# Eight background casts of cached keys and values moved to later units of a two-layer hybrid decoder step

## The diff under test

Each of the first layer's eight casts is tied to another unit. Before, they stood at the value and gate projections (`r1`) of chunks 0 to 7 of half A. After, four stand at the transposes that end chunks 1, 3, 5 and 7 (`r5`), and four at the first half of each head's state products (`rv1` with half 0). In `ORDER` the eight places were 235, 241, 252, 262, 272, 282, 294 and 305; they become 263, 283, 306, 326, 336, 345, 354 and 364. What is cast, by whom and in which order stays the same.

```diff
@@ -505,7 +505,7 @@
     at = {}
     spots = {("T", 0): [i for i, u in enumerate(ORDER) if u[0] == "f" and u[1] == 0 and u[2] in (3, 4, 5, 6, 7)],
              ("T", 1): [i for i, u in enumerate(ORDER) if u[0] == "f" and u[1] == 2 and u[2] in (3, 4, 5, 6, 7)],
-             ("CK", 0): [i for i, u in enumerate(ORDER) if u[0] == "r1" and u[1] == 0 and u[2] == "A" and u[3] < 8],
+             ("CK", 0): [i for i, u in enumerate(ORDER) if u[:3] == ("r5", 0, "A") and u[3] in (1, 3, 5, 7) or u[:2] == ("rv1", 0) and u[3] == 0],
              ("CK", 1): [i for i, u in enumerate(ORDER) if u[0] == "f" and u[1] == 3]}
     for (k, l), where in spots.items():
         js = range(5) if k == "T" else [b for b in range(16) if from_cast(("CK", l, b))]
```

## The program it belongs to

```python
def trunk_layer(x, pos, conv_buf, ret_s, mem_k, mem_v, ...):
    x = x + 0.5 * swiglu(rmsnorm(x, g_ffn1), w1a, w3a, w2a)
    proj = rmsnorm(x, g_mix) @ w_in
    c_a, c_g, r_q, r_k, r_v, r_g = jnp.split(proj, cuts, axis=-1)
    conv_out, new_buf = conv_mixer(c_a, c_g, conv_buf, ...)     # GLU, depthwise conv (31), LayerNorm, swish
    ret_out, new_s = retention_mixer(r_q, r_k, r_v, r_g, pos, ret_s, ret_gn_g)   # chunks of 128 positions
    x = x + jnp.concatenate([conv_out, ret_out], axis=-1) @ w_out
    x = x + cross_attn(rmsnorm(x, g_ca), mem_k, mem_v, w_cq, w_co)
    x = x + 0.5 * swiglu(rmsnorm(x, g_ffn2), w1b, w3b, w2b)
    return x, new_buf, new_s

for l in range(2):
    mk_p, mv_p = memory_kv(mem_prompt, g_mem[l], w_ck[l], w_cv[l])
    xp, bp, sp = trunk_layer(xp, pos_p, buf_p0, ret_p0, mk_p, mv_p, *lw)
    xs, bs, ss = trunk_layer(xs, pos_s, state_conv[l], state_ret[l],
                             cache_mem_k[l], cache_mem_v[l], *lw)
```

## Baseline

| | |
|---|---|
| time, median of three runs | 3947.38 us (3940.85 to 4389.58) |
| the profiled execution's own time | 3952.95 us |
| its span on the slowest core | 3951.1 us (cores: 3932.7 to 3951.1) |
| TensorE busy | 3852.2 us, 97% of the span |
| VectorE, ScalarE, GpSimd busy | 1996.1, 1131.4, 313.7 us |
| chain that ended last | PE 93%, DMA 4% |
| bytes read and written in device memory | 696.26 MB, 65.92 MB |

### Profiler output for the unedited kernel

One profiled execution on the slowest core, in us unless ns is written; L12 is line 12 of the kernel. 1 busy time (PEld: TensorE's weight loads), 2 busy tenths in 40 slices (PEclk: granted clock), 3 DMA queues, 4 the chain that ended last, 5 costly groups with the idle time before them and its releaser, 6 DMA issues.

```text
span 3951.1 us, 65996 instructions; the slowest of 8 cores (3932.7 to 3951.1 us)
## 1 busy us (share of the span) xinstructions
PE 3852.2 (97%) x23536; PEld 2151.3 (54%) x23536; DVE 1996.1 (51%) x3976; ACT 1131.4 (29%) x2133; POOL 313.7 (8%) x538
## 2 busy tenths in 40 slices
PE   7999989999999999999999999999999999999998
PEld 4666545555555666566654454454445566564443
DVE  3444556553455566544454655544445566435344
ACT  3121422145431123233332211343324221442112
POOL 0000011000000100100000101000000001000000
PEclk9999999999999999999999999999999999999999
DMA  7777676847844456867756247734665437332443
GB/s 153 154 149 133 78 111 123 196 87 144 149 79 75 86 89 146 135 104 109 114 87 75 52 94 153 142 65 103 136 141 96 68 56 158 61 65 58 76 90 100
DMA packets 169528, 423.81 MB, mean 107 GB/s; under 512 B 82592, under 2 KB 93600, under 8 KB 150816
## 3 DMA queue, kind: packets, MB, share of 16 engines
q0 software_dynamic: 78752, 305.43, 48.0%
q1 hardware_dynamic: 90464, 114.18, 10.6%
HBM read 696.26 MB, written 65.92 MB: 193 GB/s over the span
## 4 chain that ended last, share of the span: by engine, by line
PE 93%; DMA 4%; DVE 1%; issue 1%; ACT 1%; POOL 0%; DVEq 0%; SPq 0%; ACTq 0%; POOLq 0%
PE ps L712 45%; PE ps L725 23%; PE ps L937 6%; PE ps L784 6%; PE ps L962 3%; PE ps L773 3%; DMA Ud<-mt 1%; DMA mring<-w_in 1%; PE ps L915 1%; PE ps L883 1%; PE ps L1025 1%; DMA xT<-x 1%; PE ps L698 1%; PE ps L992 1%; PE ps L688 1%; PE ps L1014 1%
## 5 line engine op out<-in xcount | busy, mean ns | idle before, releaser
L712 PE MATMUL ps<-hF,fring 128*128 128x352 bf16 (+2 forms) x10240 | 1890.3, 344 | 15.2 <-DVE hF L1391 13.2
L712 PEld LDWEIGHTS ps<-hF,fring 128*128 128x128 bf16 x10240 | 997.0, 98 | 836.1 <-issue 40.4
L1427 DVE TENSOR_TENSOR gT<-sg,ps 128x512 bf16<-128x512 f32 (+2 forms) x640 | 379.0, 593 | 1272.6 <-PE ps L712 1121.7
L1410 DVE SCALAR_TENSOR_TENSOR xT<-ps,xT 128x384 f32<-128x384 f32 (+2 forms) x1440 | 843.0, 596 | 314.2 <-PE ps L725 165.0
L725 PE MATMUL ps<-gT,fring 128*128 128x512 bf16 (+2 forms) x5120 | 944.4, 343 | 3.4 <-DVE xT L1410 3.4
L1124 ACT ACTIVATE sg<-ps 128x512 f32<-128x512 f32 (+2 forms) x640 | 332.6, 521 | 1507.7 <-PE ps L712 1501.2
L725 PEld LDWEIGHTS ps<-gT,fring 128*128 128x128 bf16 x5120 | 497.3, 98 | 409.5 <-issue 7.5
L784 PE MATMUL ps<-mring,hM 128*128 128x512 bf16 (+1 forms) x1088 | 255.3, 387 | 13.7 <-DMA mring<-w_in 11.5
L937 PE MATMUL ps<-hM,mring 128*128 128x352 bf16 (+2 forms) x1280 | 232.9, 342 | 0.0
L1072 ACT ACT_TABLE_LOAD x157 | 201.4, 1283 | 2.8
L937 PEld LDWEIGHTS ps<-hM,mring 128*128 128x128 bf16 x1280 | 125.0, 98 | 103.6 <-issue 0.5
(11 more groups left out here) (144 smaller groups left out, 2138.3 us busy)
## 6 DMA issues: line engine op xcount, KB each, us to landing
fring<-w1a POOLq DMA_DIRECT2D x64, 512.0 KB, 7.2
fring<-w3a POOLq DMA_DIRECT2D x64, 512.0 KB, 10.3
fring<-w2a POOLq DMA_DIRECT2D x64, 512.0 KB, 8.0
fring<-w1b POOLq DMA_DIRECT2D x64, 512.0 KB, 6.4
fring<-w3b POOLq DMA_DIRECT2D x64, 512.0 KB, 8.8
fring<-w2b POOLq DMA_DIRECT2D x64, 512.0 KB, 7.0
mring<-Td SPq DMA_DIRECT2D x26, 1024.0 KB, 6.8
mring<-w_in POOLq DMA_DIRECT2D x24, 1024.0 KB, 12.1
```

Of the source, the lines that this page charges most:

```text
L712: q = mm(PF[key][:, 0:w], lhsT=self.wk(dd)[:, k, c0:c0 + 128], rhs=hF[:, k, o:o + w], start=(k == 0), stop=(k == 7))
L1410: q = stt(out=xT[:, dc, x0:x0 + w], in0=P[key][:, 0:w], scalar=scale, in1=xT[:, dc, x0:x0 + w], op0=ALU.mult, op1=ALU.add)
L1427: tt_(out=self.gT[:, fc, o:o + w], in0=self.sg[n % 2][:, 0:w], in1=PF[key][:, 0:w], op=ALU.mult).then_inc(*T.up("gT", (s, g, fc, t), frees ...
```

## A guess before measuring

TensorE was taken to bound the kernel, so only its waits could give time back. Terms 8 + 1 - 3 made 6 us less: a forecast of 3940 us, range 3927 to 3955, with 0.98 on within 2%.

## Measured

The edit hardly moved the run time (+0.48%).

The changed kernel takes 3963.65 us (median of five runs, from 3957.68) where the kernel before takes 3940.85 us (median of five). The ratio is 1.0048, 95% interval [1.0034, 1.0062], so by the ratio it is about 19 us slower. Some executions run with the cores of one die at a lower granted clock and take longer: the ratios leave them out, and where the profiled execution was one of them only its undisturbed cores are read. The outcome is within 2%, but beyond the forecast range and on the other side. The profiled execution took 3957.68 us; the spans of its cores run from 3948.4 to 3955.9 us. The profiled execution before was a long one of its kernel (3952.95 us), so the two profiled times differ by less than the medians do.

What follows compares the result with a forecast made beforehand.

Steps and rivals of the forecast that it cites:

- The gain: Wait before the first scores: moving the first cast was to give back some 8 us, at most 11.7.
- slow matmuls behind it: Right after that wait, 16 matmuls took 5.61 us where others take 3.62; a shorter wait may save 1 to 2 us.
- early wait: TensorE idle 11.70 us before 534.76 us, ahead of the first scores; about two thirds was put on the first cast.
- The loss: Last four casts, near 668 to 710 us: up to 41 us of transfers ahead of loads, most with slack; charged 3 us.
- A second reading: Where the last four casts fall, DMA share is already 0.97, 1.00 and 0.88, while TensorE loses nearly nothing.
- strongest way to the other side: Late casts delay convolution matrices or weight blocks at 680 to 800 us: 15 us of waits, early wait stays, about 3960 us.

## Afterwards

### Why the prediction was wrong

**The main cause.** The kernel became slower because the last four casts moved beside a chain of transfers with little slack: a state is stored, the block of convolution matrices is loaded into its slot, and the convolution begins. In the kernel before the block landed 4.8 us before its first use on the slowest core and at most 10.0 us before it on any. On the slowest core after the change that load took 35.8 us from issue to landing instead of 5.8, and TensorE stood 25.5 us; on all eight cores the wait is 25.1 us on average, where the kernel before had 2.8 us on one core. With all eight casts at chunk ends the wait was at most 1.0 us and the ratio to the kernel before was 1.0006 instead of 1.0048. With the four casts at the states alone, and the first four back at the value projections, the wait stayed at a mean of 25.1 us and the ratio was 1.0065.

**What bounds the kernel.** The forecast said that TensorE is the limit and that the casts matter only by what they delay. The trace bears it out: the change moved one wait away and made another, and all that lies behind the samples' convolution takes as long as before (0.5 us less in 3184).

**The gain.** The forecast took the first cast for about two thirds of the wait before the first scores, and gave 8 us, and 1 us for slow matmuls behind it. By stage the change took 6.5 us there and 2.9 us in the chunks, 9.4 together, so the stages bear this term out for the change. With only the first cast moved to the next chunk, the first scores came 4.7 us sooner: the first cast is most of it, and the other 1.8 us are not traced to a cause. But the wait is uneven: 0.4 to 13.1 us by core in the kernel before. No run without the early wait and without the late one was measurably faster than the kernel before: ratio 0.9997 [0.9978, 1.0017] with the first cast moved, 1.0000 [0.9983, 1.0016] with all casts at the ends of chunks 0 to 5. These intervals leave room for gains of 9 and 7 us, so they do not refute the term either.

**The loss, the step that failed.** The forecast charged 3 us for the late casts, with the sentence that most of the transfers behind them have slack. The stage of the states and the samples' convolution became 25.1 us longer. The slack was never read: in the timeline before, the first convolution unit starts at 719.78 us and its matrices landed at 715.0, 4.8 us earlier. The cost of a cast was too small as well: the forecast took up to 10.3 us each, the median of the kernel before, and the three in flight beside the load took 32.6, 43.1 and 39.4 us. An estimate from the forecast's own price, 3 x 10.3 - 4.8 = 26 us, comes out near the measured wait, but that is luck, since neither the casts nor the load kept to that price. A second reading failed with it: a stretch in which TensorE hardly waits and the DMA share is 0.97 to 1.00 was taken to lose little more, since nothing was lost there. Neither number tells the slack; the landing times do.

**The sum.** 8 + 1 - 3 became 9.4 - 25.1, so 15.7 us slower by stage, against about 19 us in the timed runs. The forecast also started from 3947.38 us, where the kernel before measured 3940.85; from there its sum would have been about 3935. It did name the late convolution matrices as its strongest way to the other side, at 15 us of waits with the early wait staying, for 3960 us. That this is close to the 3963.65 measured is luck in part: the late wait was 25.1 us and not 15, and the early one went away instead of staying, and the two misses nearly cancel. The way was treated as a tail, although the trace held the slack that bears on it.

**How far the size is settled.** With one cast beside the chain the wait was 4.6 us on average, with two 18.1 us (there the states' loads were late as well, by 7.0 us), and with four 25.1 us. The wait grows with the casts, but not by one fixed price each. Which transfer of the chain was stretched differs: with two casts the state's store ahead of the load on seven cores (34.9 us on the slowest), with four the load itself on six cores and the store on two (the changed kernel). Two of the four casts went out back to back on the slowest core; their spacing was never changed by itself, so number and spacing are not told apart. Placing casts at the ends of chunks 6 and 7 only moved the cost to the loads of the states, which took up to 31.9 us instead of 12.2.

**Two queues.** The casts are issued by GpSimd and the delayed load by SyncE. The load was held up by transfers of the other queue: it landed at 729.8 us, and the last cast, issued at 690.2 us, at 690.2 + 39.4 = 729.6. The Trainium skill, DMA: Bandwidth & Descriptors, section Queues, rings and completion order, says that each DMA engine takes turns between its queues, one packet at a time. The trace agrees in that SyncE's queue did not keep the load clear of GpSimd's casts. Turns of equal size would about double a load that is alone in its queue, an estimate from that page; here it took six times as long, 35.8 us against 5.8, and the measurement decides. The load was not quite alone: from 698.77 us on a state's store stood in the same queue, and it took 37.5 us. What makes both so much longer was not isolated.

### What to carry to other kernels

Before a background transfer is moved, take the transfers that will be in flight beside its new place one by one, and read for each when it lands and when it is first used. A stretch with no waits and a DMA share near one says nothing of that slack: here it was 10 us at most. Look above all where a store must land before a load may use its slot, as either of the two can be the one that is stretched. That a wait which differs widely from core to core is worth less than its mean, since the slowest of eight cores sets the time, is a guess that these runs do not settle.

### What the runs showed of the hardware

- A 1 MB load of SyncE took 5.8 us from issue to landing beside two weight blocks of GpSimd, and 35.8 us beside three casts from device memory to device memory, three weight blocks of GpSimd and, from 698.77 us, a state's store of SyncE.
- The casts themselves took 10.3 us in the median in the kernel before, and 32.6, 43.1 and 39.4 us when three were in flight together with those blocks. The first cast of the kernel before took 16.5 us.
- In the stretch from 520 to 560 us the DMA share was 0.67 with casts issued at 516.24 and 541.27 us, and 0.18 where the first cast went out at 558.56 us.
